# Head 0's f and q projections by token tile, with the norm row, the inverse root and z's weights moved

## The edit

f and q of head 0 are computed tile by tile (128 tokens, 24 matmuls each), tile u of f behind the turns of tile u + 1, tile u of q behind those of tile u + 2, in banks of their own by turns. Their sigmoids and q's product are also done by tile. The logarithm of f follows when all tiles are in. The norm row is loaded once, as 1 x 1024, and spread to 128 partitions by a product with ones. The inverse root is an add and a power on GpSimd, in place of a logarithm and an exponential on ScalarE. q's weights are loaded after token tile 1, z's have buffers of their own. The turns of a tile alternate between two pairs of banks where there were three.

```diff
-            sp.dma_start(g_row[:], norm_in.to_broadcast([P, D])).then_inc(g_loaded, 16)
+            sp.dma_start(g_one[:], norm_in).then_inc(g_loaded, 16)
+            load(pro(0), w_in_v, OFF["f"])
             load_tokens(1)
-            load(pro(0), w_in_v, OFF["f"])
+            load(pro(1), w_in_v, OFF["q"])
             for t in range(2, NC + 1):
                 load_tokens(t)
-            load(pro(1), w_in_v, OFF["q"])
-            load(pro(2), w_in_v, OFF["z"])
+            sp.wait_ge(w_hi_ready, 1)
+            for r in range(2):
+                sp.dma_start(wz_raw[:, 4 * r:4 * r + 4, :], ...).then_inc(w_loaded[0], 16)
...
# GpSimd
-            for n in range(3):
-                split_lo(pro(n))
+            for t in range(NC + 1):
+                r = tile_rows(t)
+                if t == 1:
+                    split_lo(pro(0))
+                if t == 3:
+                    split_lo(pro(1))
+                if t == 6:
+                    g.wait_ge(w_hi_ready, 3)
+                    g.tensor_tensor(wz_l[:], wz_raw[:], wz_h[:].bitcast(F32), ALU.subtract).then_inc(w_lo_ready, 1)
+                ...
+                g.wait_ge(act_done, act.at(("pro", 0), f"ss{t}"))
+                g.tensor_tensor(rstd[0:r, 0, t:t + 1], rstd[0:r, 0, t:t + 1], eps[0:r], ALU.add)...
+                g.tensor_tensor(rstd[0:r, 1, t:t + 1], rstd[0:r, 0, t:t + 1], nhalf[0:r], ALU.pow)...
...
# ScalarE, per tile
-                    a.activation(x_sq[0:r], x_t[t][0:r, :], ACT.Square, accum_out=rstd[0:r, 0, t:t + 1])...
-                    a.activation(rstd[0:r, 0, t:t + 1], ..., ACT.Ln, scale=1.0 / D, bias=eps[0:r])...
-                    a.activation(rstd[0:r, 1, t:t + 1], ..., ACT.Exp, scale=-0.5)...
+                    a.activation(x_sq[0:r], x_t[t][0:r, :], ACT.Square, scale=D ** -0.5, accum_out=rstd[0:r, 0, t:t + 1])...
+                if t in (0, 2):
+                    split_hi(pro(t // 2))
+                if t == 5:
+                    a.wait_ge(w_loaded[0], 64)
+                    a.activation(wz_h[:], wz_raw[:], ACT.Copy).then_inc(w_hi_ready, 1)
...
+                for u, name, out in ((t - 2, "f", k), (t - 3, "q", q)):
+                    if 0 <= u <= NC:
+                        a.wait_ge(pe_done, pe.at(pr, f"{name}{u}"))
+                        a.activation(out[:, tile_cols(u)], tile_bank(name, u)[:, 0:tile_rows(u)], ACT.Sigmoid)...
...
# TensorE
-            for n in range(NC + 1):
-                ...  # turns of tile n
-                for g in range(SLOTS):
-                    done = -(-(g + 1) * W // P) - 1
-                    if n == min(done + 1, NC):
-                        ...
-                        slot(pro(0), g)
-            for g in range(SLOTS):
-                t.wait_ge(act_done, act.at(pr, f"sf{g}"))
-                slot(pro(1), g)
-            for g in range(SLOTS):
-                t.wait_ge(dve_done, dve.at(pr, f"q{g}"))
-                slot(pro(2), g)
+            nc.tensor.matmul(ps_c[:, :], one_r[:], g_one[:, half(0)], start=True, stop=True)
+            nc.tensor.matmul(ps_d[:, :], one_r[:], g_one[:, half(1)], start=True, stop=True)...
+            def tile_of(name, B, u):
+                ...
+                for kt in range(KT):
+                    for m, (w, x) in enumerate(((w_h[p], xn_h), (w_h[p], xn_l), (w_l[p], xn_h))):
+                        mm = nc.tensor.matmul(tile_bank(name, u)[:, 0:tile_rows(u)], w[:, kt, :], x[:, kt, tile_cols(u)],
+                                              start=(kt == 0 and m == 0), stop=(kt == KT - 1 and m == 2))
+                ...
+            for n in range(NC + 3):
+                ...  # turns of tile n
+                u = n - 1
+                if 0 <= u <= NC:
+                    t.wait_ge(act_done, act.at(pr, f"hi_b{u}"))
+                    t.wait_ge(dve_done, dve.at(pr, f"lo_b{u}"))
+                    ...
+                    tile_of("f", pro(0), u).then_inc(pe_done, pe.tick(pr, f"f{u}"))
+                u = n - 2
+                if 0 <= u <= NC:
+                    ...
+                    tile_of("q", pro(1), u).then_inc(pe_done, pe.tick(pr, f"q{u}"))
+            for g in range(SLOTS):
+                ...  # z's three slots of 352 tokens from wz_h and wz_l, the same 24 matmuls each
...
# VectorE
-            v.wait_ge(g_loaded, 16)
+            v.wait_ge(pe_done, pe.at(pr, "gr"))
+            v.tensor_copy(g_row[:, half(1)], ps_d[:])...   # the other half is copied by ScalarE
...
+                u = t - 3
+                if 0 <= u <= NC:
+                    v.wait_ge(act_done, act.at(pr, f"sigq{u}"))
+                    tt(q[:, tile_cols(u)], q[:, tile_cols(u)], tile_bank("q", u)[:, 0:tile_rows(u)], ALU.mult)...
```

More of the change, by code:

```diff
@@ L101, in hybrid_step @@
     each_tile = lambda s, first=0, last=KT: [f"{s}{n}" for n in range(first, last)]
-    per_tile = lambda first, second: [f"{s}{t - d}" for t in range(NC + 2) for d, names in ((0, first), (1, second))
-                                      for s in names if 0 <= t - d <= NC]
+    per_tile = lambda *names: [f"{s}{t - d}" for t in range(NC + len(names)) for d, of in enumerate(names)
+                               for s in of if 0 <= t - d <= NC]
     quarters = range(2 * NC // QU)
@@ L120, in hybrid_step @@
     act = Steps([
-        ("pro", ["lb0", "lb1"] + per_tile(["ss", "ln", "rstd"], ["hi_a", "hi_b"]) + each_slot("sf") + ["lnf"]
-         + each_slot("sigq") + each_slot("sigz"), 1, 0),
+        ("pro", ["gr0", "lb0", "lb1"] + per_tile(["ss"], ["hi_a", "hi_b"], ["sf"], ["sigq"]) + ["lnf"] + each_slot("sigz"), 1, 0),
         ("head", norms + exponentials + turned + each_slot("sf") + ["lnf", "sigq0"] + squares_of_head
@@ L143, in hybrid_step @@
     dve = Steps([
-        ("pro", ["par", "lbm", "lbd0", "lbd1", "lbs", "lbr", "lb", "oml", "noml", "mean"] + per_tile(["xn"], ["lo_a", "lo_b"])
-         + ["att0", "atts0", "reset", "reset_p", "reset_s"] + exponents[:2] + each_slot("q") + exponents[2:] + each_slot("z"), 1, 0),
+        ("pro", ["par", "lbm", "lbd0", "lbd1", "lbs", "lbr", "lb", "oml", "noml", "mean", "gr1"] + per_tile(["xn"], ["lo_a", "lo_b"], [], ["q"])
+         + ["att0", "atts0", "reset", "reset_p", "reset_s"] + exponents + each_slot("z"), 1, 0),
         ("head", ["ha"] + products + chain + masked + exponents + ["q0"] + gated_head
@@ L162, in hybrid_step @@
     pe = Steps([
-        ("pro", ["par"] + [f"{s}{t}" for t in range(NC + 1) for s in ("xa", "xb")], 1, 0),
+        ("pro", ["par", "gr"] + per_tile(["xa", "xb"], ["f"], ["q"]), 1, 0),
         ("head", head_products, HEADS - 1, 0),
@@ L173, in hybrid_step @@
     pool = Steps([
-        ("pro", ["eps"], 1, 0),
+        ("pro", ["eps", "nhalf", "one"] + [f"{s}{t}" for t in range(NC + 1) for s in ("me", "rstd")], 1, 0),
         ("head", ["v3_lo", "vexp", "s0e"], HEADS - 1, 0),
@@ L208, in hybrid_step @@
         eps = sb("eps", [P, 1])
+        nhalf = sb("nhalf", [P, 1])
         mg_area = ExitStack()
         ha = sb("ha", [P, HEADS, T], where=mg_area)
+        mg_area.close()
+        wz_raw = sb("wz_raw", [P, KT, P], where=mg_area)
+        wz_h = sb("wz_h", [P, KT, P], F32R, where=mg_area)
+        wz_l = sb("wz_l", [P, KT, P], F32R, where=mg_area)
         mg_area.close()
@@ L328, in hybrid_step @@
         rows = sb("rows", [32, P], where=area)
+        g_one = sb("g_one", [1, D], where=area)
+        one_r = sb("one_r", [1, P], where=area)
         area.close()
@@ L378, in hybrid_step @@
         is_last = lambda i: isinstance(i, int) and i == HEADS - 1
-        turn_banks = lambda t: (((ps_a, ps_c, ps_e)[t % 3], "a"), ((ps_b, ps_d, pj[2])[t % 3], "b"))
+        turn_banks = lambda t: (((ps_a, ps_c)[t % 2], "a"), ((ps_b, ps_d)[t % 2], "b"))
+        tile_bank = lambda name, t: {"f": (ps_e, pj[0]), "q": (pj[1], pj[2])}[name][t % 2]
+        tile_cols = lambda t: slice(t * P, t * P + tile_rows(t))
         tile_rows = lambda t: P if t < NC else NS
@@ L405, in _ @@
             sp.dma_start(rows[16:17, :], a_gnorm).then_inc(consts_loaded, 16)
-            sp.dma_start(g_row[:], norm_in.to_broadcast([P, D])).then_inc(g_loaded, 16)
+            sp.dma_start(g_one[:], norm_in).then_inc(g_loaded, 16)
+            load(pro(0), w_in_v, OFF["f"])
             load_tokens(1)
-            load(pro(0), w_in_v, OFF["f"])
+            load(pro(1), w_in_v, OFF["q"])
             for t in range(2, NC + 1):
                 load_tokens(t)
-            load(pro(1), w_in_v, OFF["q"])
-            load(pro(2), w_in_v, OFF["z"])
+            sp.wait_ge(w_hi_ready, 1)
+            for r in range(2):
+                sp.dma_start(wz_raw[:, 4 * r:4 * r + 4, :], w_in_v[:, 4 * r:4 * r + 4, OFF["z"]:OFF["z"] + P]).then_inc(w_loaded[0], 16)
             sp.wait_ge(pe_done, pe.at(("pro", 0), f"xb{NC}"))
@@ L563, in _ @@
             g.memset(eps[:], EPS).then_inc(pool_done, pool.tick(("pro", 0), "eps"))
-            for n in range(3):
-                split_lo(pro(n))
```

(131 more changed lines are left out.)

## The computation

```python
xn = x * rsqrt(mean(x * x, -1) + EPS) * norm_in          # per token
h  = einsum('btd,dc->btc', xn, w_in)                     # q, f, i, z, ... for 8 heads of 128
q  = silu(h_q)
f  = lb + (1 - lb) * sigmoid(h_f);  k = 1 - f;  logf = log(f)
v  = h_i
S_t = diag(f_t) S_{t-1} + k_t^T v_t;   o_t = S_t^T q_t   # per head, then normalised
ha = o * silu(h_z)                                       # attention branch, merge and output follow
```

## Baseline

| what | value |
|---|---|
| median of 3 executions | 1325.11 us (1325.05 to 1325.72) |
| profiled execution, its own time | 1324.93 us |
| its span | 1323.0 us |
| TensorE (PE) busy | 1286.8 us, 97% |
| VectorE (DVE) busy | 585.6 us, 44% |
| ScalarE (ACT) busy | 519.6 us, 39% |
| GpSimd (POOL) busy | 261.1 us, 20% |
| PE busy in 0 to 10, 10 to 20, 20 to 30, 30 to 40 us | 0.28, 5.91, 7.61, 8.20 us |
| PE busy from 50 to 110 us | 60 of 60 us |

### One profiled run, no edit

The page is one execution under the profiler, slowest core; times in us unless marked ns, Lnnn a source line. Parts: engine busy times, 40 slices in busy tenths (PEclk is TensorE's granted clock), DMA queues, the critical chain, the costliest instruction groups (busy, mean ns, idle before and its releaser), DMA issues.

```text
span 1323.0 us, 22284 instructions
## 1 busy us (share of the span) xinstructions
PE 1286.8 (97%) x8892; PEld 1224.3 (93%) x8892; DVE 585.6 (44%) x1213; ACT 519.6 (39%) x1035; POOL 261.1 (20%) x119
## 2 busy tenths in 40 slices
PE   4999999999999999999999999999999999999998
PEld 4999999999999999999999999999998899999885
DVE  5546657574847465600000155555555202335122
ACT  6453635445353535511111255555555314114111
POOL 0222221222322222222222111111110111342000
PEclk9999999999999999999999999999999899999999
DMA  6212121302021221121111311111100312241330
GB/s 197 66 33 66 35 64 34 79 18 79 18 79 34 78 56 43 34 64 48 48 41 43 84 33 33 33 33 33 33 17 1 106 32 64 58 102 33 116 126 37
DMA packets 136767, 73.85 MB, mean 56 GB/s; under 512 B 37185, under 2 KB 133138, under 8 KB 136690
## 3 DMA queue, kind: packets, MB, share of 16 engines
q1 hardware_dynamic: 136706, 72.99, 20.0%
HBM read 63.77 MB, written 10.22 MB: 56 GB/s over the span
## 4 chain that ended last, share of the span: by engine, by line
PE 62%; issue 25%; POOL 6%; DVE 4%; ACT 2%; DMA 1%; SPq 0%; POOLq 0%; ACTq 0%
PE pj L972 43%; POOL w_l L560 5%; PE pj L988 3%; PE pj L1319 3%; DVE scores L1595 2%; PE ps_a L1319 1%; PE ps_e L1319 1%; PE ps_e L1210 1%; PE ps_a L1175 1%; PE ps_d L1210 1%; DVE scores L1583 1%; PE ps_d L1319 1%; PE ps_b L1319 1%; PE ps_c L1319 1%; PE ps_a L1198 1%
## 5 line engine op out<-in xcount | busy, mean ns | idle before, releaser
L972 PE MATMUL pj<-xn_h,w_h 128*128 128x352 f32 x1704 | 563.2, 330 | 5.6 <-POOL w_l L560 2.1
L972 PE MATMUL pj<-xn_h,w_l 128*128 128x352 f32 x1704 | 551.5, 324 | 0.0
L972 PE MATMUL pj<-xn_l,w_h 128*128 128x352 f32 x1704 | 551.2, 323 | 0.0
L560 POOL TENSOR_TENSOR w_l<-w_raw,w_h 128x1024 fp32r<-128x1024 f32 x82 | 203.4, 2480 | 689.8 <-ACT w_h L632 689.8
L972 PEld LDWEIGHTS pj<-xn_h,w_h 128*128 128x128 f32 x1704 | 323.7, 190 | 15.1 <-issue 5.3
L972 PEld LDWEIGHTS pj<-xn_l,w_h 128*128 128x128 f32 x1704 | 324.4, 190 | 0.1
L972 PEld LDWEIGHTS pj<-xn_h,w_l 128*128 128x128 f32 x1704 | 323.8, 190 | 0.0
L632 ACT ACTIVATE w_h<-w_raw 128x1024 fp32r<-128x1024 f32 x82 | 86.4, 1054 | 114.4 <-PE pj L972 100.2
L1552 DVE TENSOR_TENSOR mg<-sg,pj 128x352 f32 (+1 forms) x24 | 12.4, 522 | 151.8 <-PE pj L972 150.4
L840 ACT ACTIVATE scores<-scores,stat 128x256 f32<-128x256 f32 (+1 forms) x128 | 61.4, 481 | 0.0
L972 PE MATMUL pj<-hl_l,w_h 128*128 128x352 f32 x168 | 54.2, 323 | 0.0
(11 more groups left out here) (361 smaller groups left out, 2014.4 us busy)
## 6 DMA issues: line engine op xcount, KB each, us to landing
w_raw<-in_w_in_dram SPq DMA_DIRECT2D x132, 256.0 KB, 3.4
x_t<-in_x_prompt_dram SPq DMA_DIRECT2D x8, 512.0 KB, 9.4
s<-in_state_hgrn_dram SPq DMA_DIRECT2D x8, 512.0 KB, 4.2
out_dram<-s SPq DMA_DIRECT2D x8, 512.0 KB, 3.2
w_raw<-in_w_pa_dram SPq DMA_DIRECT2D x16, 256.0 KB, 3.0
w_raw<-in_w_pb_dram SPq DMA_DIRECT2D x16, 256.0 KB, 4.3
wo_raw<-in_w_out_dram SPq DMA_DIRECT2D x8, 512.0 KB, 3.6
x_o<-in_x_prompt_dram SPq DMA_DIRECT2D x8, 512.0 KB, 4.1
```

Of the source, the lines that this page charges most:

```text
L560: g.tensor_tensor(w_l[p][:], w_raw[p][:], w_h[p][:].bitcast(F32), ALU.subtract).then_inc(w_lo_ready, 1)
L972: mm = nc.tensor.matmul(pj[g][:, 0:W], w[:, kt, :], x[:, kt, span(g)], start=(kt == 0 and m == 0), stop=(kt == KT - 1 and m == 2))
```

## Timing with the edit

The edit cost 2.3% of the run time.

The changed kernel takes 1355.09 us (median of 4, 1355.00 to 1359.34) against 1325.41 us before: a ratio of 1.0228, 95% interval 1.0216 to 1.0241. It is slower by 29.7 us. Its profiled execution has a span of 1353.2 us, 30.2 us more than before.

The account below looks back on a forecast made before the run. TensorE bounds almost from the start: 14.5 us, plus turns 7.0, f and q 47.5, slow first turns about 1, z 11.6, ends at 81.6 us, 13.8 us later than 67.8. Forecast 1339 us, range 1331 to 1346.

Parts of the forecast that it names:

- the price of a load: TensorE, f and q of head 0: each of 432 tile matmuls costs 0.11 us, not 0.058 us; 47.5 us in all.
- z's last slot would end: TensorE, end of head 0's projections: 81.6 us, 13.8 us later than the 67.8 us before.
- tile 1's turns begin: TensorE, prologue: near 14.5 us, with the weights' remainder taking 2.35 us on GpSimd ahead of tile 1's root.
- f's last tile, q's last two, at full clock: TensorE, last tile matmuls of f and q: 0.11 us each, part of the 47.5 us for f and q.
- from q's last tile to block i: z's 11.6 us, "the exponents still fit": TensorE, end of prologue: only z's three slots, 11.6 us, follow f and q; head 0's exponents add nothing.
- the other turns and tiles, slow first turns with them: TensorE, prologue: eight tiles' turns 7.0 us, about 1 us for slow first turns, and the rest of f and q's 47.5 us.
- the new norm row for a help: Prologue: the shorter norm transfer helps, but only engines that no longer bind; no size given.
- the exponents of head 0 still fit behind z and the next block: Head 0's exponents, end of prologue: hidden behind z's projections and the next block, adding no time.
- The way to the other side: TensorE, f and q: loads hide, matmuls cost 0.058 us, f and q 25.1 us, kernel 1316.5 us; faster given 0.07.

## Looking back

### Why the prediction was right about the direction and wrong about the time

**The main cause.** f and q as 432 matmuls of 128 columns (32 in the last tile) instead of 144 of 352 columns: each has the price of a weight load, 0.11 us, and their work, 47.5 us, is larger than the idle time it was moved into, 18.0 of the first 40 us in the kernel before. With f and q put back into slots, and with them the order of f's logarithm and q's sigmoids, the kernel took 1335.63 instead of 1355.09 us: 19.5 of the 29.7 us. That is the tile form as a whole; a clock that fell and a chain that came out of hiding, both below, are in it, and by subtraction about half is left for the loads themselves. The prediction had the price of a load right. It said 0.11 us for each tile matmul; the changed kernel shows 2.63 us for 24, and 0.11 us between loads.

The Trainium skill's page "TensorE: Matmul & The Clock Gate", section "LDWEIGHTS (loading the stationary operand)", has a load's time in ns go by its columns divided by 1.2, whatever the rows; for 128 columns that is 107 ns, as an estimate from its formula. The trace agrees with 0.11 us between loads at a granted clock of 1.00, while at 0.50 it shows some 0.21 us, and there the measurement decides.

**What the prediction missed.** It put the loss at 13.8 us, where 29.7 us were measured. It said that z's last slot would end, and with it block i start, at 81.6 us, 13.8 us later than before, and its sum leaves all that lies behind unchanged; block i started at 94.90 us. The 13.3 us between the two are made of these:

| step of the prediction | forecast | measured | difference |
|---|---|---|---|
| tile 1's turns begin | 14.5 us | 18.54 us | 4.0 us |
| f's last tile, q's last two, at full clock | 7.9 us | 13.95 us | 6.0 us |
| from q's last tile to block i: z's 11.6 us, "the exponents still fit" | 11.6 us | 14.5 us | 2.9 us |
| the other turns and tiles, slow first turns with them | 47.6 us | 47.9 us | 0.3 us |

The first is the start. The prediction saw GpSimd's remainder of the weights ahead of tile 1's root, but took the new norm row for a help. In the trace the product with ones that spreads it holds TensorE until 8.76 us, ScalarE copies its half ahead of the exponentials and a table load, and tile 0's squares begin at 10.88 us instead of 5.94 us. Then VectorE's scaling of tile 0 takes 3.33 us instead of 1.28 us, beside GpSimd's remainder from 13.06 to 15.41 us. With the norm row loaded by one transfer again, tile 1's turns came 2.4 us and the end of block i 2.6 us earlier; the other 1.6 us of the start were not taken apart.

The second is the clock, which the sum held at full speed but for 1 us of slow first turns. It fell to 0.50 in the last tile's 32-column matmuls and stayed there for 17 us. With 128 columns moved for that tile, and transfers nearly as busy beside it, the clock stayed at 1.00 and all three tiles took their full-clock time.

The third is the step "the exponents of head 0 still fit behind z and the next block". They do not stand behind block i: z's product, which frees block i's bank, comes after them on VectorE, and the logarithm that they need comes after q's last sigmoid on ScalarE. In the changed kernel this shows little by itself: z's first slot at the low clock takes 2.1 of the 2.9 us, and TensorE idles 0.8 us. But the chain stood ready behind it. In all three kernels measured with this order block i started 14.5 us behind q's last tile, also where z took its full-clock time. With only the last tile widened to 128 columns, this chain took most of the clock's gain back (2.9 us of idle TensorE, then a clock of 0.81 and 0.76), and the kernel took 1353.62 us. With f's logarithm put ahead of q's last sigmoids as well, block i ended 8.9 us earlier than in the changed kernel and the kernel took 1348.07 us.

At the end of block i the loss of 27.5 us thus divides into 8.9 us of clock and chain, 10.4 us for the tiles beyond that (what slots gave back, 19.4 us, less 8.9 us: a difference of two runs, not a run of its own), 6.1 us that came back when, with f and q in slots, the norm row was loaded by one transfer and tile 1's root put ahead of GpSimd's remainder again (that kernel took 1330.95 us), and 2.0 us that no run took apart. TensorE's extra work was 432 x 0.11 less 144 x 0.16 = 24.4 us; that 10.4 us of it show at the end of block i means, as an estimate, that some 14 us of it did fit into time that was idle before. The further 2.7 us behind block i were not taken apart either; they come bit by bit: the lag is 28.4 us at the end of the last head (569.4 against 541.0 us) and 30.2 us at the end.

The way to the other side, matmuls of 0.058 us by their columns, did not happen: 32 and 128 columns cost the same 0.11 us at full clock.

### What to carry to other kernels

Before work is cut into more and narrower matmuls to fill an idle stretch, price each by the distance of its weight loads, here 0.11 us, and compare the sum with the idle time, not with the old work: below about 240 columns of this type (352 x 0.11 / 0.160) the load sets the price, by estimate. Then follow the next engine's program order from the last piece of the moved work to the next block; a chain that was hidden for long can become the bound as soon as that piece comes later. A narrow last piece can be made as wide as the others at no price, where the load is the price anyway (here loads 0.11 us apart at full clock, with 32 columns as with 128).

### What the runs showed of the hardware that was not expected

TensorE's granted clock fell from 1.00 to 0.50, the level of 1.2 GHz, while the engine was busy without a gap. Before the fall it had done turns and matmuls of 128 columns at 1.00 for some 46 us and then about a dozen of 32 columns; it stayed low through 24 matmuls of 128 columns, 24 more of 32 and most of a slot of 352, some 17 us in all. With 128 columns in the last tile as well it did not fall there, beside transfers nearly as busy (DMA share 0.85 from 66 to 70 us, against 1.02 and 0.82 in its two halves).

VectorE operations with two inputs from SBUF and GpSimd's subtraction did not run side by side: the later one waited. Tile 0's scaling (1.28 us by itself) began at 13.16 us, inside GpSimd's 13.06 to 15.41 us, and took 3.33 us. The first subtraction for the exponents began at 86.34 us, inside GpSimd's 85.62 to 88.50 us, and took 3.25 us; where it began ahead of GpSimd, in the kernel with f and q in slots, it took 1.22 us. The Trainium skill's page "SBUF — State Buffer", section "SBUF: two separate sides", says that the two engines hold a shared pair of ports as a lock for a whole instruction; both places agree in that VectorE waited GpSimd's instruction out, with 2 us lost in each.
